# First group's token tiles in four buffers, ahead of the sample's state and the weights, and its transposes in six PSUM banks

## The chip, the cores and the metric

The kernel runs on all 8 cores of one Trainium2 chip. Each core runs the same program on its own data, and nothing is exchanged between them. The metric is the time of the slowest core in microseconds of the device. A profile records one execution; the rows below are of its slowest core, core 0.

## The reference

One step of a streaming encoder with one layer, in float32:

```python
h = layer_norm(x, ln_in_g, ln_in_b)
m, kb, vb, wkv, sh = token_mixer(h, pos, csh, cw, ck, cv, lp)
h = layer_norm(ALPHA * h + m, ln1_g[l], ln1_b[l])
f, cb = conv_ffn(h, cf, lp)
h = layer_norm(ALPHA * h + f, ln2_g[l], ln2_b[l])
...
def token_mixer(x, pos, shift_prev, wkv0, k_buf, v_buf, lp):
    p = x @ lp['w_in']
    # one part of p: windowed attention with rotary positions
    # other part: RWKV-7, with shift_prev as the row before the first
    #             and wkv0 as the state before the first
    mixed = jnp.concatenate([att.astype(x.dtype), rw_out], axis=-1) @ lp['w_out']
```

It is done for 4 new streams of 2048 frames (D_MODEL 2048, states zero) and for 8 running streams of 32 frames (the sample) with given attention caches, RWKV state `state_wkv` and shift row `state_shift`.

## The kernel before

Each core takes 2048 frames of a stream (its own 1024 and the 1024 that lead up to them) and one sample stream. The frames are worked on in four groups `gi` of 512, each of four token tiles of 128 frames by 2048 features.

The mixing stage is written out as a table of rounds, `ROUNDS`. Each engine walks the table in the same order and issues its own part of each step: L normalises a token tile, T transposes it into features by tokens, X and P project it onto the RWKV columns and prepare a unit of two heads, V solves the chunks, R runs the recurrence, Q normalises its output, A begins the attention. Then follow the rest of the attention, the output projection and the feed-forward part. Waits between engines are semaphores made by `Signals`: `inc` names an event, `need` waits for it. PSUM banks are handed out by `Ring`: `take` gives the next bank of a ring and the event that its last holder has been read.

The start, which the change touches, goes as follows.

SP (`sp_program`) loads token tile 0, then five small tensors that all count on one semaphore, `const_ld`: `cst` (constants, 480 KB), `vec` (vectors, 96 KB), `flag`, `carry["s"]` (the sample's shift row) and `S32["s"]` (the sample's RWKV state, 256 KB in 1024 rows of 64 values). Then it loads token tile 1. Group 0 has two buffers, `xt[0]` and `xt[1]`, used in turn: tile 2 waits until tile 0's normalised copy `xnb` is written, tile 3 for that of tile 1, and the sample's tile (`load_x(1, 4)`) for that of tile 2. The later groups have `xt[0]` alone.

POOL (`pool_program`) at the same time issues casting loads, float32 to bf16: two weight tiles of `w_rw` into `wsl`, the low-rank matrices `lwa`, `lg`, `lgb`, and two more weight tiles. It waits for nothing.

VectorE and ScalarE begin with a wait for `const_ld`. VectorE makes a few constants (L1613 to 1622). For each tile it then takes the statistics (`bn_stats`, L1590, `bn_aggr`, L1594), ScalarE makes the reciprocal deviation (L1210, L1212), VectorE the bias (L1597), and ScalarE writes the normalised copy `xnb` in bf16 in two halves (L1219). Tile n+1 starts on VectorE after the bias of tile n.

TensorE waits for all four `xnb`, and then makes, for each of the 16 columns `kc` of 128 features, four matmuls against the identity into one bank (`transposes`). The ring `IP` has two banks. ScalarE evicts the even columns (L1225), VectorE the odd ones (L1602), with scale and bias, into `hT`. When all 16 are there, the first projection starts (`inproj`, the low-rank columns `lor0`), and TensorE has no wait for the token tiles from then on.

`carry["s"]` is first used when group 1 begins its projections (L1667), `S32["s"]` when the sample's recurrence begins (L1329).

Of the kernel before, what the change touches and what calls it, by code (L numbers as in the profile page):

```python
# [382 lines left out]
def build(table):  # L383
# [74 lines left out]
    for nm, n in (("pIP", 1024), ("pPS", 512), ("pR", 512), ("pVA", 512), ("pVC", 512), ("pVB", 1024)):  # L458
# [2 lines left out]
           psum["pVB"][:, 0:512], psum["pVB"][:, 512:1024]]  # L461
    RINGS = {"IP": Ring(psb[0:2]), "PS": Ring(psb[2:3]), "R": Ring(psb[3:4]), "VA": Ring(psb[4:5]), "VC": Ring(psb[5:6]),
             "VB": Ring([psum["pVB"][:, :]]), "TT": Ring(psb[6:8]), "PJ": Ring(psb[2:3]), "RT": Ring(psb[3:5]), "SC": Ring([psum["pVB"][:, :], psum["pIP"][:, :]]), "all": Ring(psb)}
    TGM = GT + TS


# [50 lines left out]
    Os = at("Os", ars_at, [128, 8, TS])  # L517
    mid = Region(74688, 128992)
    xnb = [mid.take("xnb%d" % i, [128, D], BF16) for i in range(4)]
    xt = [mid.take("xt0", [128, D]), at("xt1", 202720, [128, D])]  # L520
    sig = sq = mid.take("sig_sq", [128, GT])
    cum = kkt = mid.take("cum_kkt", [128, GT])
    av = lt = mid.take("av", [128, GT])
# [148 lines left out]
    def ended(stage):  # L672
        return [("end", stage, e) for e in ENG]

    def hT_ready(gi):
        return [("hT", gi, 14), ("hT", gi, 15)] + ([("hTs",)] if gi == 1 else [])

# [71 lines left out]
    def pe_program(pe):  # L749
# [12 lines left out]

        def transposes(gi, i):
            for kc in range(4 * i, 4 * i + 4):
                pb, free = IP.take(("hp", gi, kc))
                for w in s.need("pe", *[("xnb", gi, n) for n in range(4)], *free): pe.wait_ge(*w)
                for n in range(4):
                    r_ = mm(pb[:, n * 128:(n + 1) * 128], xnb[n][:, kc * 128:(kc + 1) * 128], identb, True, True)
                r_.then_inc(*s.inc("pe_done", ("hp", gi, kc)))
# [426 lines left out]
    def act_program(act):  # L1196
# [8 lines left out]
        def normalised(gi, n, j):  # L1205
            rows = TS if n == 4 else 128
            mv = mvt[n % 2]
            if j == 2:
                for w in s.need("act", ("agg", gi, n)): act.wait_ge(*w)
                act.activation(mv[:rows, 2:3], mv[:rows, 1:2], AF.Ln, bias=LN_EPS, scale=1.0).then_inc(*s.inc("act_done", ("lnv", gi, n)))  # L1210
                for w in s.need("act", ("lnv", gi, n)): act.wait_ge(*w)
                act.activation(mv[:rows, 2:3], mv[:rows, 2:3], AF.Exp, scale=-0.5).then_inc(*s.inc("act_done", ("rstd", gi, n)))  # L1212
            elif j >= 3:
                before = [("hp", 0, 15)] if n == 4 else [("hp", gi - 1, 15)] if gi else []
                before += [("hps",)] if (gi, n) == (1, 0) else []
                c0 = 1024 * (j - 3)
                x_ = xt[n % 2 if gi == 0 else 0]
                for w in s.need("act", ("mv", gi, n), *before): act.wait_ge(*w)
                r_ = act.activation(xnb[n % 4][:rows, c0:c0 + 1024], x_[:rows, c0:c0 + 1024], AF.Identity, bias=mv[:rows, 3:4], scale=mv[:rows, 2:3])  # L1219
                r_.then_inc(*s.inc("act_done", ("xnb", gi, n) if j == 4 else ("xnb0", gi, n)))  # L1220

        def features(gi, i):
            for kc in (4 * i, 4 * i + 2):
                for w in s.need("act", ("hp", gi, kc), *([("spill", gi - 1)] if gi >= 2 else []), *([("kept",)] if gi == 2 else [])): act.wait_ge(*w)
                act.activation(hT[:, kc, 0:GT], IP.at(("hp", gi, kc))[:, :], AF.Identity, bias=vec[:, V_LNB + kc:V_LNB + kc + 1],  # L1225
                               scale=vec[:, V_LNG + kc:V_LNG + kc + 1]).then_inc(*s.inc("act_done", ("rd", ("hp", gi, kc)), ("hT", gi, kc)))

        def shifted(gi, nm, u):
# [92 lines left out]
        def recur(gi, h, c, hop):  # L1321
            K = (gi, h, c)
            smp = h == "S"
            if hop == 0:
                if c == 0:
                    p_ = rec_before(gi, h)
                    for w in s.need("act", ("dve_setup",), *(rec_done(*p_) if p_ else []), *state_before(gi, h)): act.wait_ge(*w)
                    if smp:
                        r_ = act.copy(Sb[:].rearrange("p a b i -> p (a b) i"), S32["s"][:])  # L1329
                    else:  # L1330
                        r_ = act.copy(Sb[:, 0, :, :], S32["p"][:, 4 * h:4 * h + 4, :])
                    r_.then_inc(*s.inc("act_done", ("Sb",) + K))
                ring = VA if smp else RINGS["R"]
                w_ = 512 if smp else 256
                for w in s.need("act", ("pX",) + K): act.wait_ge(*w)
                act.copy(Xb[:, 0:w_ // 64, :].rearrange("p h i -> p (h i)"), ring.at(("pX",) + K)[:, 0:w_]).then_inc(
                    *s.inc("act_done", ("Xb",) + K, ("rd", ("pX",) + K)))
            elif hop == 2 and (smp or c >= oc0(gi, 0)):
                for w in s.need("act", ("pO",) + K, *([] if smp else [("St",) + K])): act.wait_ge(*w)
                if smp:  # L1340
                    r_ = act.copy(Os[:, :, :], c3(VC.at(("pO",) + K)[:, 0:512], 8)[:, :, 0:TS])
                else:
                    r_ = act.copy(O_[h][:, :, c, :], c3(RINGS["R"].at(("pS",) + K)[:, 256:512], 4))
                r_.then_inc(*s.inc("act_done", ("O",) + K, ("rd", ("pO" if smp else "pS",) + K)))
# [225 lines left out]
    def dve_program(dve):  # L1570
# [8 lines left out]
        def normalised(gi, n, j):  # L1579
            rows = TS if n == 4 else 128  # L1580
            st, mv = stt_[n % 2], mvt[n % 2]
            if j < 2:
                x_ = xt[n % 2 if gi == 0 else 0]
                if j == 0:
                    i = [x[1:3] for x in FLAT if x[0] == "L" and x[3] == 0].index((gi, n))
                    order = [x[1:3] for x in FLAT if x[0] == "L" and x[3] == 0 and x[2] % 2 == n % 2]
                    i = order.index((gi, n))
                    for w in s.need("dve", ("xt", gi, n), *([("xnb",) + order[i - 1]] if i else [])): dve.wait_ge(*w)
                for i in (2 * j, 2 * j + 1):
                    r_ = dve.bn_stats(st[:rows, i * 6:(i + 1) * 6], x_[:rows, i * 512:(i + 1) * 512])  # L1590
                r_.then_inc(*s.inc("dve_done", ("bn", gi, n, j)))
                if j == 1:
                    for w in s.need("dve", ("bn", gi, n, 1)): dve.wait_ge(*w)
                    dve.bn_aggr(mv[:rows, 0:2], st[:rows, :]).then_inc(*s.inc("dve_done", ("agg", gi, n)))  # L1594
            elif j == 2:
                for w in s.need("dve", ("rstd", gi, n)): dve.wait_ge(*w)
                dve.scalar_tensor_tensor(mv[:rows, 3:4], mv[:rows, 0:1], -1.0, mv[:rows, 2:3], ALU.mult, ALU.mult).then_inc(*s.inc("dve_done", ("mv", gi, n)))  # L1597

        def features(gi, i):
            for kc in (4 * i + 1, 4 * i + 3):  # L1600
                for w in s.need("dve", ("hp", gi, kc), *([("spill", gi - 1)] if gi >= 2 else []), *([("kept",)] if gi == 2 else [])): dve.wait_ge(*w)
                dve.tensor_scalar(hT[:, kc, 0:GT], IP.at(("hp", gi, kc))[:, :], vec[:, V_LNG + kc:V_LNG + kc + 1],  # L1602
                                  vec[:, V_LNB + kc:V_LNB + kc + 1], ALU.mult, ALU.add).then_inc(*s.inc("dve_done", ("rd", ("hp", gi, kc)), ("hT", gi, kc)))

        def sample_in():
# [48 lines left out]
        def low_rank(gi, t):  # L1654
            if t == 0:
# [8 lines left out]
                    for w in s.need("dve", ("dve_setup",)): dve.wait_ge(*w)  # L1664
                r_ = dve.tensor_tensor(mc["p"][:], carry["p"][:], vec[:, V_MU:V_MU + NRW], ALU.mult)
                if gi == 1:
                    r_ = dve.tensor_tensor(mc["s"][:], carry["s"][:], vec[:, V_MU:V_MU + NRW], ALU.mult)  # L1667
                r_.then_inc(*s.inc("dve_done", ("mc", gi)))
                for w in s.need("dve", ("mc", gi)): dve.wait_ge(*w)
# [443 lines left out]
    def pool_program(pool):  # L2113
# [31 lines left out]
        def load_att(blks, *before):  # L2145

            for w in s.need("pool", *before): pool.wait_ge(*w)
            for blk in blks:
                pool.dma_start(out=wab[:, (blk + 1) % 5], in_=w_att[blk]).then_inc(*s.inc("wab_ld%d" % blk, ("wab", blk), by=16))

        for q in range(2):
            load_rw(q)
        for o_, i_ in ((lwa, lora_wa), (lg, lora_g), (lgb, lora_gb)):
# [140 lines left out]
    def sp_program(sp):  # L2294
        def load_x(gi, n, *before):
            rows = TS if n == 4 else 128
            i = n % 2 if gi == 0 else 0
            src = xsmp[0:rows, :] if n == 4 else xseq[gi * GT + n * 128:gi * GT + n * 128 + rows, :]
            for w in s.need("sp", *before): sp.wait_ge(*w)
            sp.dma_start(out=xt[i][:rows, :], in_=src).then_inc(*s.inc("xt_ld%d" % i, ("xt", gi, n), by=16))  # L2300

        load_x(0, 0)
        for o_, i_ in ((cst[:], consts[:, 0:960]), (vec[:], vecs), (flag[:], flag_d), (carry["s"][:], sshift_in), (S32["s"][:], swkv_in.rearrange("h p i -> p h i"))):
            sp.dma_start(out=o_, in_=i_).then_inc(*s.inc("const_ld", ("const_ld",), by=16))
        load_x(0, 1)
        load_x(0, 2, ("xnb", 0, 0))
        load_x(0, 3, ("xnb", 0, 1))
        load_x(1, 4, ("xnb", 0, 2))
        for n in range(4):
            load_x(1, n, ("xnb", 1, n - 1 if n else 4))  # L2310
        for gi in (1, 2):
# [293 lines left out]
```

## Time and profile before

| what | us |
|---|---|
| three timed runs | 2555.23, 2584.96, 2762.41 |
| their median | 2584.96 |
| the profiled execution | 2551.14 |
| its span on core 0 (slowest) and on core 7 (fastest) | 2549.6 and 2530.2 |
| TensorE busy on core 0 | 2129.4 |
| VectorE, ScalarE, GpSimd busy | 1370.5, 1085.5, 585.5 |

The span goes from the first to the last instruction of a core. PE is TensorE, PEld its weight loads, DVE VectorE, ACT ScalarE, POOL GpSimd, SP the queue of SyncE. An idle time stands in brackets with what ended it. The clock is the mean that TensorE was granted, as a share of full speed.

### The profile page before, as it was taken

The page shows a single profiled execution, that of the slowest core. Times are in us where ns is not written, and L with a number is a line of the kernel's source. Part 1 is how long each engine was busy: PE and PEld are TensorE (multiplying, and loading weights), DVE is VectorE, ACT ScalarE, POOL GpSimd, SP SyncE. Part 2 cuts the span into 40 slices and gives each one's busy share as a digit, 9 for nine tenths or more (in the row PEclk, how much of TensorE's full clock was granted, in tenths as well). Part 3 has the DMA queues.
Part 4 walks back from the last instruction along what each step waited for, and adds up shares of the span by engine and source line. Part 5 has one row for each costly group of instructions (what it writes and reads, how often), then busy time and mean ns, then how long its engine had stood idle before and what let it go on. Part 6 is the DMA issues. An engine that isn't in the chain of part 4 may idle for free.

```text
span 2549.6 us, 59609 instructions; the slowest of 8 cores (2530.2 to 2549.6 us)
## 1 busy us (share of the span) xinstructions
PE 2129.4 (84%) x23004; PEld 1274.4 (50%) x23196; DVE 1370.5 (54%) x2958; ACT 1085.5 (43%) x2119; POOL 585.5 (23%) x696
## 2 busy tenths in 40 slices
PE   1767777678787788888788986999999999999994
PEld 0334444445444344444344444666666666666662
DVE  2556566545565455644455348666631166665457
ACT  2666576555654455532356126333310033333124
POOL 0333234323332333322243330100001000001000
PEclk9888799878898888989785998999999999999997
DMA  5332344333432224240001432644334544444644
GB/s 126 84 76 44 73 88 93 68 84 68 84 60 43 51 52 78 42 113 1 12 11 26 67 56 48 108 73 71 65 63 75 95 75 72 73 73 66 105 84 144
DMA packets 62134, 177.90 MB, mean 70 GB/s; under 512 B 11968, under 2 KB 20832, under 8 KB 58880
## 3 DMA queue, kind: packets, MB, share of 16 engines
q0 software_dynamic: 41088, 139.15, 32.8%
q1 hardware_dynamic: 20768, 34.93, 4.1%
q8 instruction: 188, 3.08, 0.5%
q14 instruction: 90, 0.74, 0.1%
HBM read 300.40 MB, written 12.79 MB: 123 GB/s over the span
## 4 chain that ended last, share of the span: by engine, by line
PE 67%; DVE 12%; ACT 10%; issue 8%; DMA 2%; POOL 1%; DVEq 0%; ACTq 0%; SPq 0%; POOLq 0%
PE pIP L752 22%; PE pVB L752 10%; PE pPS L752 8%; PE pVA L752 6%; PE pVC L752 5%; PE pR L752 5%; PE pVA L753 3%; PE pVB L753 3%; PE pVC L753 2%; DVE WT L1765 2%; PE pR L753 1%; ACT WT L1313 1%; DMA S_s<-swkv_in 1%; ACT P L1420 1%; ACT VT L1318 1%
## 5 line engine op out<-in xcount | busy, mean ns | idle before, releaser
L752 PE MATMUL pIP<-hT,wsl 128*128 128x512 bf16 (+2 forms) x1675 | 371.3, 362 | 42.6 <-issue 18.6
L752 PEld LDWEIGHTS pIP<-hT,wsl 128*128 128x128 bf16 x1840 | 147.3, 103 | 208.0 <-issue 111.1
L752 PE MATMUL pIP<-h1T,wsl 128*128 128x354 bf16 (+1 forms) x1056 | 167.6, 317 | 20.6 <-ACT h1T L1486 20.6
L2139 POOL DMA_DIRECT2D wsl<-w_up x88 | 46.5, 531 | 550.1 <-PE pIP L752 188.9
L1765 DVE TENSOR_TENSOR WT<-pVB,WT 128x512 bf16<-128x512 f32 (+1 forms) x131 | 89.2, 681 | 148.8 <-PE pVB L753 135.6
L752 PE MATMUL pVB<-h1T,wsl 128*128 128x354 bf16 (+1 forms) x1056 | 165.7, 314 | 2.9 <-DVE acc L2034 2.9
L752 PEld LDWEIGHTS pIP<-h1T,wsl 128*128 128x128 bf16 x1056 | 103.2, 98 | 80.2 <-issue 21.5
L753 PE MATMUL pVA<-Lk,WT 64*64 64x64 bf16 (+1 forms) x2624 | 75.7, 199 | 80.9 <-ACT WT L1313 78.3
L752 PEld LDWEIGHTS pVB<-h1T,wsl 128*128 128x128 bf16 x1056 | 102.6, 97 | 60.8 <-issue 3.2
L753 PEld LDWEIGHTS pVA<-Lk,WT 64*64 64x64 bf16 (+1 forms) x2624 | 58.9, 112 | 141.8 <-issue 141.7
L2125 POOL DMA_DIRECT2D wsl<-w_rw x98 | 57.4, 588 | 269.4 <-PE pIP L752 186.7
L1310 ACT CAST Lk<-pVA 128x512 bf16<-128x512 f32 (+1 forms) x164 | 94.8, 578 | 53.1 <-PE pVA L753 52.3
L753 PE MATMUL pVB<-WT,Lk 64*64 64x128 bf16 (+2 forms) x3152 | 111.6, 214 | 2.9 <-DVE W L1742 1.2
L1313 ACT CAST WT<-pVB 128x512 bf16<-128x512 f32 (+1 forms) x131 | 76.2, 582 | 87.2 <-DVE WT L1765 80.6
L2143 POOL DMA_DIRECT2D wsl<-w_dn x64 | 34.2, 539 | 340.4 <-PE pVB L752 104.1
L2206 POOL TENSOR_TENSOR S_p<-St,PC 128x256 f32<-128x256 f32 x64 | 53.0, 829 | 254.8 <-DVE St L1796 219.4
L1505 ACT ACTIVATE acc<-pVA,cvb,cvw 128x352 f32<-128x352 f32 (+1 forms) x33 | 21.3, 645 | 202.8 <-PE pVA L752 178.6
L753 PEld LDWEIGHTS pVB<-WT,Lk 64*64 64x64 bf16 (+1 forms) x3152 | 88.7, 116 | 22.8 <-issue 22.5
L752 PE MATMUL pIP<-cb,xnb 128*128 128x128 bf16 (+1 forms) x272 | 34.1, 288 | 78.8 <-ACT xnb L1219 55.5
L752 PE MATMUL pVA<-h1T,wsl 128*128 128x354 bf16 (+1 forms) x528 | 84.7, 312 | 1.4 <-DVE acc L2034 1.4
L752 PE MATMUL pPS<-h1T,wsl 128*128 128x354 bf16 (+1 forms) x528 | 84.7, 312 | 0.0
L752 PE MATMUL pR<-h1T,wsl 128*128 128x354 bf16 (+1 forms) x528 | 84.7, 312 | 0.0
(535 smaller groups left out, 4913.5 us busy)
## 6 DMA issues: line engine op xcount, KB each, us to landing
wsl<-w_rw POOLq DMA_DIRECT2D x98, 512.0 KB, 5.5
wsl<-w_up POOLq DMA_DIRECT2D x88, 512.0 KB, 6.2
wsl<-w_dn POOLq DMA_DIRECT2D x64, 352.0 KB, 5.8
xt<-xseq SPq DMA_DIRECT2D x16, 1024.0 KB, 5.2
wsl<-w_out POOLq DMA_DIRECT2D x16, 512.0 KB, 6.1
wab<-w_att POOLq DMA_DIRECT2D x5, 1024.0 KB, 13.1
h1T<-w_dn POOLq DMA_DIRECT2D x12, 352.0 KB, 17.9
y_main<-RB SPq DMA_DIRECT2D x8, 352.0 KB, 2.3
```

Of the source, the lines that this page charges most:

```text
L752: return pe.matmul(out, lhsT, rhs, start=start, stop=stop)
L753: return pe.matmul(out, lhsT, rhs, start=start, stop=stop, tile_position=pos)
L1310: act.copy(Lk[k % 2][:, :, 0:C], c3(VA.at(("A", k) + K)[:, 0:512], NCH)[:, :, 0:C]).then_inc(*s.inc("act_done", ("L", k) + K, ("rd", ("A", ...
L1313: act.copy(WT[k % 2][:, :, 0, 0:C], c3(VB.at(("B", k) + K)[:, :], NCH)[:, :, 0:C]).then_inc(*s.inc("act_done", ("W", k) + K, ("rd", ("B", ...
L1318: act.copy(VTu[:, :, x, :], c3(VC.at(("tr", x) + K)[:, :], NCH)).then_inc(*s.inc("act_done", ("rd", ("tr", x) + K), *([("VTd",) + K] if x ...
L1420: act.activation(pf[:, i, 0:nk], pb[:, i * 256:i * 256 + nk], AF.Exp, bias=st["nm"][:, i:i + 1], scale=ATT_SCALE, accum_out=st["den"][:, i ...
L1505: act.activation(acc[:, 0:n], pb[:, 2:2 + n], AF.Identity, bias=cvb[:, ft:ft + 1], scale=cvw[:, ft, 2:3]).then_inc(*s.inc("act_done", ("cv ...
L1765: dve.tensor_tensor(dst, c3(VB.at(("B", k) + K)[:, :], NCH)[:, :, 64:64 + C], WT[(k - 1) % 2][:, :, 1, 0:C], ALU.add).then_inc(*s.inc("dve ...
L2125: pool.dma_start(out=wsl[q % NWB][:], in_=w_rw[tile_of(nm, u)]).then_inc(*s.inc("w_slot%d" % (q % NWB), ("wrw", q), by=16))
L2139: pool.dma_start(out=wsl[slot][:], in_=w_up[x[1]]).then_inc(*s.inc("w_slot%d" % slot, ("ld",) + x, by=16))
L2143: pool.dma_start(out=dst, in_=src).then_inc(*s.inc("w_slot%d" % slot if slot < NSLOT else "w_keep%d" % (slot - NSLOT), ("ld",) + x, by=16))
L2206: pool.tensor_tensor(st, St[:, 0:w_, :], b3(pc_, 64), ALU.mult).then_inc(*s.inc("pool_done", ("S32",) + K))
```

## The change

Group 0 gets four tile buffers: `xt2` and `xt3` lie where the first half's projected tensors come later. SP loads tile 0, `cst`, `vec`, `flag` and then tiles 1 to 3 without a wait. The sample's tile now waits for tile 0's normalised copy, and behind it come `carry["s"]` and `S32["s"]` on a semaphore of their own, `state_ld`, for which VectorE waits at L1667 and ScalarE at L1329. POOL waits for token tile 1 before its first weight load. The transposes of group 0 go round six banks in place of two, and the rings that own those banks start with the last columns as holders.

```diff
+    RINGS["T0"] = Ring(psb[0:6])
+    for nm, b_, kc_ in (("IP", 0, 12), ("IP", 1, 13), ("PS", 0, 14), ("R", 0, 15), ("VA", 0, 10), ("VC", 0, 11)):
+        RINGS[nm].held[b_] = ("hp", 0, kc_)
...
-    xt = [mid.take("xt0", [128, D]), at("xt1", 202720, [128, D])]
+    xt = [mid.take("xt0", [128, D]), at("xt1", 202720, [128, D]), at("xt2", 128992, [128, D]), at("xt3", 137184, [128, D])]
...
+    def turns(gi):
+        return RINGS["T0"] if gi == 0 else RINGS["IP"]
...
-                pb, free = IP.take(("hp", gi, kc))
+                pb, free = turns(gi).take(("hp", gi, kc))
...
-                x_ = xt[n % 2 if gi == 0 else 0]
+                x_ = xt[n if gi == 0 else 0]
...
                     if smp:
+                        for w in s.need("act", ("state_ld",)): act.wait_ge(*w)
                         r_ = act.copy(Sb[:].rearrange("p a b i -> p (a b) i"), S32["s"][:])
...
                 if gi == 1:
+                    for w in s.need("dve", ("state_ld",)): dve.wait_ge(*w)
                     r_ = dve.tensor_tensor(mc["s"][:], carry["s"][:], vec[:, V_MU:V_MU + NRW], ALU.mult)
...
+        for w in s.need("pool", ("xt", 0, 1)): pool.wait_ge(*w)
         for q in range(2):
             load_rw(q)
...
         load_x(0, 0)
-        for o_, i_ in ((cst[:], consts[:, 0:960]), (vec[:], vecs), (flag[:], flag_d), (carry["s"][:], sshift_in), (S32["s"][:], swkv_in.rearrange("h p i -> p h i"))):
+        for o_, i_ in ((cst[:], consts[:, 0:960]), (vec[:], vecs), (flag[:], flag_d)):
             sp.dma_start(out=o_, in_=i_).then_inc(*s.inc("const_ld", ("const_ld",), by=16))
-        load_x(0, 1)
-        load_x(0, 2, ("xnb", 0, 0))
-        load_x(0, 3, ("xnb", 0, 1))
-        load_x(1, 4, ("xnb", 0, 2))
+        for n in range(1, 4):
+            load_x(0, n)
+        load_x(1, 4, ("xnb", 0, 0))
+        for o_, i_ in ((carry["s"][:], sshift_in), (S32["s"][:], swkv_in.rearrange("h p i -> p h i"))):
+            sp.dma_start(out=o_, in_=i_).then_inc(*s.inc("state_ld", ("state_ld",), by=16))
```

## Rows read from the trace of the kernel before

**Rows 1.** Spans of the cores and mean granted TensorE clock.
```profile
core 0: 2549.6 us, clock 0.912
...
core 7: 2530.2 us, clock 0.922
```

**Rows 2.** Stretches: length, each engine's busy us (instructions), granted clock, DMA share, GB/s.
```profile
0.00:67.00 67.00, 8.91 (x64) 5.64 (x64) 19.31 (x43) 18.62 (x25) 4.04 (x11) 1.00 0.51 120
67.00:500.00 433.00, 313.97 (x6144) 192.44 (x6206) 248.73 (x588) 278.80 (x470) 158.03 (x172) 0.88 0.37 75
```

**Rows 3.** The chain in order of time, its first 200 us: start, length, what.
```profile
3.63 25.23 DMA S_s<-swkv_in
```

**Rows 4.** Timeline of the start: start, length, instruction, idle time before it and releaser.
```profile
28.95 0.23 DVE L1613 CAST cb<-cst 128x128 bf16<-128x128 f32 x1 [28.95 <-DMA S_s<-swkv_in]
...
35.30 2.47 DVE L1590 BATCH_NORM_STATS2 st<-xt 128x6 f32<-128x512 f32 x4
35.45 2.37 ACT L1219 ACTIVATE xnb<-xt,mv 128x1024 bf16<-128x1024 f32 x2 [0.36 <-DVE mv L1597]
...
42.95 2.47 DVE L1590 BATCH_NORM_STATS2 st<-xt 128x6 f32<-128x512 f32 x4 [3.96 <-DMA xt<-xseq]
...
46.85 2.47 DVE L1590 BATCH_NORM_STATS2 st<-xt 128x6 f32<-128x512 f32 x4 [0.21 <-DMA xt<-xseq]
...
53.15 1.01 PE L752 MATMUL pIP<-cb,xnb 128*128 128x128 bf16 x8 [53.15 <-ACT xnb L1219]
53.84 0.78 ACT L1225 ACTIVATE hT<-pIP,vec 128x512 bf16<-128x512 f32 x1 [0.83 <-PE pIP L752]
54.27 0.81 DVE L1602 TENSOR_SCALAR hT<-pIP,vec 128x512 bf16<-128x512 f32 x1 [3.73 <-PE pIP L752]
...
66.25 0.81 DVE L1602 TENSOR_SCALAR hT<-pIP,vec 128x512 bf16<-128x512 f32 x1 [0.84 <-PE pIP L752]
...
67.59 6.69 PE L752 MATMUL pIP<-hT,wsl 128*128 128x512 bf16 x21 [1.45 <-DVE mc_p L1665]
```

**Rows 5.** Timeline of the loads' issues on SP's and POOL's queues, 0 to 5 us.
```profile
1.06 0.38 SPq L2300 DMA_DIRECT2D xt<-xseq  x1
...
1.55 1.20 POOL L2125 DMA_DIRECT2D wsl<-w_rw  x2 [0.85 <-POOLq L384]
...
2.43 0.63 SPq L2304 DMA_DIRECT2D flagt<-flag  x1
...
4.32 10.38 SPq L2300 DMA_DIRECT2D xt<-xseq  x1
```

**Rows 6.** DMA issues of 0 to 2, 0 to 100, 4 to 6 us; KB, us to landing.
```profile
xt<-xseq SPq DMA_DIRECT2D x1, 1024.0 KB, 5.3
wsl<-w_rw POOLq DMA_DIRECT2D x1, 512.0 KB, 11.2
...
flagt<-flag SPq DMA_DIRECT2D x1, 0.5 KB, 14.9
...
wsl<-w_rw POOLq DMA_DIRECT2D x2, 512.0 KB, 22.1
```

**Rows 7.** Stretches of the loads: columns as in rows 2, last two DMA share, GB/s.
```profile
2.50:5.00 2.50, 0.00 (x0) 0.00 (x0) 0.00 (x0) 0.00 (x0) 2.50 (x6) 1.00 0.98 344
5.00:7.50 2.50, 0.00 (x0) 0.00 (x0) 0.00 (x0) 0.00 (x0) 0.40 (x1) 1.00 0.93 200
```

**Rows 8.** Timeline of TensorE's weight loads, one ahead of each matmul, first projection.
```profile
71.43 0.15 PEld L752 LDWEIGHTS pIP<-hT,wsl 128*128 128x128 bf16 x1 [0.28 <-issue]
71.74 2.04 PEld L752 LDWEIGHTS pIP<-hT,wsl 128*128 128x128 bf16 x10 [0.17 <-issue]
```

**Rows 9.** Timeline: first uses of the sample's tile, a low-rank matrix, the sample's state.
```profile
75.39 1.27 DVE L1590 BATCH_NORM_STATS2 st<-xt 32x6 f32<-32x512 f32 x2
...
76.97 0.37 PE L753 MATMUL pPS<-lor,lwa 64*128 64x512 bf16 x1 [2.69 <-ACT lor L1254]
...
621.77 0.62 ACT L1329 CAST Sb<-S_s 128x512 bf16<-128x512 f32 x1
```

More of the change, by code:

```diff
@@ L1224, in features @@
                 for w in s.need("act", ("hp", gi, kc), *([("spill", gi - 1)] if gi >= 2 else []), *([("kept",)] if gi == 2 else [])): act.wait_ge(*w)
-                act.activation(hT[:, kc, 0:GT], IP.at(("hp", gi, kc))[:, :], AF.Identity, bias=vec[:, V_LNB + kc:V_LNB + kc + 1],
+                act.activation(hT[:, kc, 0:GT], turns(gi).at(("hp", gi, kc))[:, :], AF.Identity, bias=vec[:, V_LNB + kc:V_LNB + kc + 1],
                                scale=vec[:, V_LNG + kc:V_LNG + kc + 1]).then_inc(*s.inc("act_done", ("rd", ("hp", gi, kc)), ("hT", gi, kc)))
@@ L1582, in normalised @@
             if j < 2:
-                x_ = xt[n % 2 if gi == 0 else 0]
+                x_ = xt[n if gi == 0 else 0]
                 if j == 0:
@@ L1601, in features @@
                 for w in s.need("dve", ("hp", gi, kc), *([("spill", gi - 1)] if gi >= 2 else []), *([("kept",)] if gi == 2 else [])): dve.wait_ge(*w)
-                dve.tensor_scalar(hT[:, kc, 0:GT], IP.at(("hp", gi, kc))[:, :], vec[:, V_LNG + kc:V_LNG + kc + 1],
+                dve.tensor_scalar(hT[:, kc, 0:GT], turns(gi).at(("hp", gi, kc))[:, :], vec[:, V_LNG + kc:V_LNG + kc + 1],
                                   vec[:, V_LNB + kc:V_LNB + kc + 1], ALU.mult, ALU.add).then_inc(*s.inc("dve_done", ("rd", ("hp", gi, kc)), ("hT", gi, kc)))
@@ L2296, in load_x @@
             rows = TS if n == 4 else 128
-            i = n % 2 if gi == 0 else 0
+            i = n if gi == 0 else 0
             src = xsmp[0:rows, :] if n == 4 else xseq[gi * GT + n * 128:gi * GT + n * 128 + rows, :]
```

## Prediction

> **What bounds the kernel now.** I read four views in this order, of which the last is the timeline. The spans of the cores first: the slowest is core 0 with 2549.6 us; the execution took 2551.14 us, so 1.5 us lie around the span [rows 1]. Then the table of stretches: TensorE is busy 8.9 of the first 67 us, and 314 of the next 433 [rows 2]. A change in loads can move little unless it works where TensorE has nothing to do, and that is the start. There the chain of work that ended last has one piece of 25.23 us, the sample's state (S_s) coming in, and ends it with the first VectorE instruction at 28.95 [rows 3, 4]. VectorE waits there for all five small loads, because they count on one semaphore, const_ld; the token tile itself had long landed (1.06 + 5.3 = 6.4 us) [rows 5, 6]. After that the start is a serial string: statistics of tile n, scale, normalised copy, statistics of tile n+1; then 16 transposes; then the first projection at 67.59 [rows 4]. Everything later hangs on that instant through the round table, so what is saved before it should be saved at the end.
>
> **State out of the constants' wait.** New SP order: tile 0, consts, vecs, flag, tiles 1 to 3. const_ld then needs three loads. consts and vecs carry 0.59 MB; the rate with only SP's queue moving was 344 GB/s [rows 7], so they follow tile 0 (6.4) after 1.7 us. The flag is 128 packets of 4 bytes. From its landing (2.43 + 14.9 = 17.3) to that of S_s (3.63 + 25.23 = 28.9), 11.5 us, came 1152 small packets between the weights' ones [rows 3, 5, 6]; that is 1.3 us for 128, and alone less: I take 0.4. Sum 8.5 us, VectorE's first instruction at 8.6. **Gain 28.95 - 8.6 = 20.3 us.** Bounds: not before tile 0 (6.4, gain 22.5), and not after the flag's landing of now, 17.3, with weights beside it (gain 11.5). I take the near end, since POOL's new wait keeps the weights out until tile 1 has landed.
>
> **Four tiles in four buffers.** Now tile 2 waits for buffer 0 and tile 3 for buffer 1; VectorE sat idle 3.96 and 0.21 us for them [rows 4]. With own buffers both waits should go: **gain 4.2 us**, if the data is there. VectorE would ask for tile 1 at 6.35 us after its first instruction (35.30 - 28.95), for tile 2 at 10.0 (42.95 - 3.96 - 28.95) and tile 3 at 13.7 [rows 4]: 15.0, 18.6 and 22.3. One tile is 1.05 MB, at the same 344 GB/s 3.1 us; behind the flag they land at 11.6, 14.7 and 17.8. POOL issues its first weight at 11.6. Today its loads, issued from 1.55, join between 5.0 and 7.5: the rate falls from 344 to 200 GB/s at the same DMA share [rows 5, 7]. So they would join near 15.1, with 2.7 us of tile 3 still to come; at half the rate it lands at 20.4, 1.9 us early. SP's own queue could hold them back too: the issue of tile 1 took 10.38 us, with 1664 packets asked for ahead of it [rows 5]; ahead of tile 3 there are now 768, so I expect none of that. Bounds: gain 4.2, or, if the rest of tile 3 goes at a quarter of the rate (25.9), 3.6 less.
>
> **What is moved past what.** POOL's wait has seven loads behind it (four weights, three low-rank matrices) and nothing else that is due: its first arithmetic comes after the first projections. At the present landing times, 11.2 us for the first weight and 22.1 for the last two, which stand five issues of 0.6 us behind it [rows 5, 6], they would land at 22.9 and near 37; the first projection wants the first weight at about 37, and the low-rank matrices 9.4 us later (76.97 against 67.59) [rows 4, 9], ahead of the second weight. Cost nothing; the cover is 14 us, and a first weight later than that is paid one for one. SP's wait for tile 0's copy now stands ahead of the sample tile, the shift row and S_s. That copy ends 8.9 us after VectorE's first instruction (35.45 + 2.37 - 28.95) [rows 4], so they are issued near 17.5, and even at S_s's 25.2 us of now are in by 43; S_s is first used at 621.8, the shift row in group 1, and the sample's tile at 75.4, which comes to 43 when all moves up; but that tile is the first of the three and a quarter of a token tile [rows 9]: cost nothing. The two added waits on state_ld (VectorE in group 1, ScalarE at 622) find it long met: nothing, and no gain either.
>
> **Six banks for the transposes.** With two banks TensorE idles until an eviction frees one. The first two columns of transposes were evicted from 53.84 (ScalarE) and from 54.27 (VectorE): 0.43 us for one column of four matmuls when the bank is free [rows 4]. All sixteen then need 15 x 0.43 = 6.45 us from the first to the last eviction, against 66.25 - 53.84 = 12.4 now [rows 4]. **Gain 6.0 us.** VectorE's eight evictions take 0.81 each, so they just keep pace: with a faster TensorE the last would start 0.43 + 7 x 0.81 = 6.1 us after the first, which caps the gain at 6.3. Lower bound 0, if evictions and not banks set the pace.
>
> **TensorE's clock.** The first projection began at the lower level: one 512-column matmul each 0.43 us (0.15 + 0.28, 1.2 GHz) from 67.59 to 71.7, ten of them, then one each 0.20 (2.04 for 10, 2.4 GHz) [rows 4, 8]. The transposes before it were broken by waits. In the new kernel they are back to back for 6.9 us, and 1.3 us idle follow. TensorE had worked back to back from 67.59 when its clock rose, so I expect the projection to begin at the upper level: **gain 10 x 0.21 = 2.1 us**, bounds 0 and 2.1. The granted clock in the row of 0 to 67 us is 1.00 [rows 2], so nothing is taken off there. The Trainium skill, TensorE: Matmul & The Clock Gate, section "Part 4: PE-mode transpose", says that the full clock doesn't engage in transpose mode; these transposes are plain matmuls with the identity, and by that rule applied to them the last term would be 0 and the total 2.1 us less.
>
> **Sum.** 20.3 + 4.2 + 6.0 + 2.1 = 32.6 us. The first transpose should start at 28.6 (8.6 + 53.15 - 28.95 - 4.2), the last eviction at 35.8, the first projection at 37.1. Against the profiled execution: 2551.1 - 32.6 = 2518.5 us. The timed runs were 2555.2, 2585.0 and 2762.4, all above it; their lowest by 4 us. I predict 2521 for a timed run, 1.3% less than the profiled or the lowest run before.
>
> **Rivals.** *The data is late* (12%): the start is bound by bytes, not by the wait. For it: DMA engines were at a share near 1 from 2.5 to 7.5 us [rows 7], and the change reorders bytes, it removes none. Against: the tiles' 4.2 MB at 344 GB/s are 12.2 us. Price: const_ld at 17.3 costs 8.8 us and tile 3 another 3.6; gain 20, 2531 us. The Trainium skill, DMA: Bandwidth & Descriptors, section "Queues, rings and completion order", has each DMA engine alternate between the queues that have work, packet by packet; that is a way in which weights could slow tile 3 after all.
>
> *The clock takes it back, slower than before* (6%): one chip, eight cores; an idle start may be what lets the later stages have their clock. Place: the stretches after 67 us, where core 0 was granted 0.88 [rows 2]. Price from two cores of this execution: core 0 at 0.912 took 2549.6, core 7 at 0.922 took 2530.2, so 0.010 is worth about 19 us [rows 1]. A fall of 0.017 eats the gain; from there on the kernel is slower, at 0.030 by 25 us (2576). Against: 30 us of idling are 1.2% of the span, and the grant was 1.00 only while TensorE idled.
>
> *The clock gives more* (11%): the same relation upwards; 0.010 more adds 19 us, 2502, just at 2%.
>
> *The six banks do nothing* (6%): the pace is that of evictions or of TensorE's waits; 6.0 us less, and the projection starts cold: 2529. It would show as two columns in each 1.6 us, as now.
>
> **How the numbers follow.** The forecast has 65%. Its own range, from the bounds above, is a gain of 11.5 to 35.1 us, with 0.3% of spread: 2508 to 2548. The range must reach some way to the timed runs shown, whose middle one lies 34 us over the profiled execution, and to the stronger clock: 2500 to 2560. About 2% is what a measurement of this kernel tells from no change. The forecast, late data and idle banks lie within it: 83%; of the clock giving more, I count 10% beyond it (runs that spread as those of before help there); of the clock taking back, 3% beyond on the other side. That makes 0.10, 0.87 and 0.03.
>
> **What the next profile would show.** Right: VectorE's first instruction near 8.6 us and released by the flag, no DMA wait before the four statistics, transposes from 28.6 with evictions 0.4 to 0.5 us apart, the first projection at 37 with matmuls 0.21 us apart from its start, and from there every row some 32 us earlier. Wrong: a DMA wait ahead of the first projection, a mean granted clock of core 0 away from 0.912 by more than 0.005, or a shift of the start that the attention or the feed-forward stage no longer has.

## Result, and the profile after

| | before | after |
|---|---|---|
| timed runs, median (lowest) | 2554.2 (2546.4) us, 20 runs | 2529.2 (2518.8) us, 20 runs |
| profiled execution | 2551.14 us | 2524.19 us |
| slowest core | core 0, 2549.6 us | core 6, 2522.6 us |

The ratio is 0.990, with a 95% interval of 0.988 to 0.991: 26.3 us saved (22.5 to 29.9), 1.0%. In some executions of these kernels the cores of one die are granted a lower clock and the time is up to 9% longer (4 of the 20 before, 7 of the 20 after); the medians in the table hold them, the ratios and the means over several executions leave them out. The forecast was a gain of 32.6 us and a time of 2521; the measured time lies 8 us over that and inside the range, and the gain lies 6 us under the forecast, clear of its interval.

The cores of the kernel after, to be held against [rows 1]:
```profile
core 0: 2520.3 us, clock 0.914
...
core 7: 2515.3 us, clock 0.916
```
The mean granted clock of all cores is 0.913 to 0.918, where it was 0.912 on core 0 and 0.922 on core 7. Core 7, the fastest before, lost some clock, and core 0, the slowest before, gained a little. The table of stretches, with the columns of [rows 2], cut now at the new first projection:
```profile
0.00:37.00 37.00, 6.15 (x64) 6.00 (x64) 18.17 (x42) 18.33 (x25) 4.06 (x11) 1.00 0.92 215
37.00:500.00 463.00, 343.33 (x6519) 208.13 (x6521) 262.46 (x619) 296.40 (x511) 162.85 (x179) 0.86 0.36 77
```
TensorE still does its 64 transposes there, but the stretch is 37 us and not 67; the DMA engines are now at a share of 0.92 in it, not 0.51. From the chain of work that ended last, the piece that stands where S_s stood [rows 3] (start, length, what):
```profile
2.44 7.54 DMA flagt<-flag
```
The timeline of core 0's start, which answers to [rows 4, 5]:
```profile
3.79 1.64 SPq L2310 DMA_DIRECT2D xt<-xseq  x3
10.08 0.23 DVE L1621 CAST cb<-cst 128x128 bf16<-128x128 f32 x1 [10.08 <-DMA flagt<-flag]
...
11.51 2.46 DVE L1598 BATCH_NORM_STATS2 st<-xt 128x6 f32<-128x512 f32 x4
14.00 1.20 POOL L2134 DMA_DIRECT2D wsl<-w_rw  x2 [13.30 <-DMA xt<-xseq]
...
16.42 2.47 DVE L1598 BATCH_NORM_STATS2 st<-xt 128x6 f32<-128x512 f32 x4
...
20.06 2.47 DVE L1598 BATCH_NORM_STATS2 st<-xt 128x6 f32<-128x512 f32 x4
...
23.70 2.48 DVE L1598 BATCH_NORM_STATS2 st<-xt 128x6 f32<-128x512 f32 x4
...
30.00 1.01 PE L759 MATMUL pIP<-cb,xnb 128*128 128x128 bf16 x8 [30.00 <-ACT xnb L1226]
30.69 0.78 ACT L1232 ACTIVATE hT<-pIP,vec 128x512 bf16<-128x512 f32 x1 [0.83 <-PE pIP L759]
...
36.85 0.81 DVE L1610 TENSOR_SCALAR hT<-pR,vec 128x512 bf16<-128x512 f32 x1
...
37.77 4.44 PEld L759 LDWEIGHTS pIP<-hT,wsl 128*128 128x128 bf16 x22 [1.79 <-issue]
37.80 4.91 PE L759 MATMUL pIP<-hT,wsl 128*128 128x512 bf16 x22 [1.65 <-DVE mc_p L1673]
```
SP hands out tiles 1 to 3 in 1.64 us, where the issue of tile 1 alone took 10.38. VectorE begins at 10.08 instead of 28.95, released by the flag, and none of its four rows of statistics has a DMA behind it: the waits of 3.96 and 0.21 us are gone. First to last eviction is 36.85 - 30.69 = 6.16 us instead of 12.4. For the first projection I go by its first weight load, because the record of its first matmul is missing on some cores (x21 in [rows 4], x22 here): on core 0 before, that load stood in the same view as
```profile
67.17 0.14 PEld L752 LDWEIGHTS pIP<-hT,wsl 128*128 128x128 bf16 x2 [1.31 <-issue]
```
so the projection starts 29.4 us earlier (67.17 to 37.77). Term by term: 18.87 (first VectorE instruction), 4.28 (from there to the first transpose, 24.20 to 19.92) and 6.25 (evictions), together 29.40; the last step, from the last eviction to the projection, is 0.92 in both.

Where the 30 us went afterwards I read from landmarks, each as a mean over the eight cores, since single cores scatter. The first projection is its first weight load; group 1 starts with VectorE's copy `hs<-hT`; the last projection is the start of the last `pIP<-hT,wsl` matmul; the attention begins with the first `pIP<-wab,hs` matmul. The rows e1 to e9 are the experiments described below. Times in us from the start of each core's span; "before" has two profiles.

| | first projection | group 1 starts | last projection | first attention matmul | end | last projection to attention |
|---|---|---|---|---|---|---|
| before | 68.3 | 281.2 | 1083.0 | 1134.8 | 2542.2 | 51.8 |
| before, again (e8) | 68.7 | 282.1 | 1085.5 | 1137.2 | 2543.5 | 51.7 |
| after | 38.1 | 248.8 | 1054.1 | 1107.9 | 2516.0 | 53.8 |
| e1, banks only | 62.5 | 273.6 | 1078.6 | 1131.7 | 2538.2 | 53.1 |
| e2, two banks | 44.1 | 257.4 | 1064.2 | 1115.8 | 2523.2 | 51.6 |
| e3, weights at once | 48.7 | 260.7 | 1065.9 | 1119.2 | 2526.3 | 53.3 |
| e5, four empty instructions | 38.0 | 250.9 | 1056.4 | 1108.1 | 2515.8 | 51.7 |
| e6, early statistics | 33.6 | 246.4 | 1053.0 | 1106.9 | 2514.2 | 53.9 |
| e7, state first | 44.6 | 256.8 | 1062.5 | 1115.2 | 2521.9 | 52.7 |
| e9, all three | 33.1 | 244.9 | 1048.1 | 1099.8 | 2507.2 | 51.7 |

Against the mean of the two befores, the gain is 30.4 us at the first projection (68.5 to 38.1), 32.9 where group 1 starts, 30.2 at the last projection, 28.1 at the attention and 26.9 at the end. The forecast's 32.6 are complete only once the first projection has run, since one of its terms lies inside it. So the start gave what was forecast, and 6 us of it went missing later. One profile is one execution; over all executions behind the ratios the mean span of the eight cores is 2543.5 us for the kernel before (25 executions, timed beside the experiments) and 2516.0 for the kernel after (13), a gain of 27.5, so the missing part is not an accident of this profile. 2.0 to 2.1 us of that fall in one short stretch, the last column. Its idle time on core 4, from the timeline of TensorE:
```profile
1066.52 0.63 PE L760 MATMUL pVA<-Lk,WT 64*64 64x64 bf16 x16 [1.26 <-ACT WT L1320]
1066.94 0.24 PE L760 MATMUL pVB<-WT,Lk 64*64 64x64 bf16 x1
1069.39 0.63 PE L760 MATMUL pVB<-WT,Lk 64*64 64x64 bf16 x15 [2.21 <-issue]
```
A group of sixteen matmuls without any wait among them stops after the first for 2.21 us, and the idle time is "issue": no engine and no transfer that the profile shows ended it. Summed over the stretch it is 0.0 to 2.5 us by core after (0.0, 1.4, 2.2, 0.8, 2.5, 1.1, 1.7, 1.1), and at most 0.7 before.

### The profile page after: what moved, and what is told of

It reads as the page before. It is cut to its first block, busy times and chain, and to the rows that moved or that the text cites. A ratio compares the mean times of both kernels' runs of the same rounds, so it can differ in the third digit from the quotient of the medians.

```text
span 2522.6 us, 59798 instructions; the slowest of 8 cores (2510.9 to 2522.6 us)
## 1 busy us (share of the span) xinstructions
PE 2149.1 (85%) x23196; PEld 1271.8 (50%) x23196; DVE 1370.2 (54%) x2958; ACT 1086.1 (43%) x2119; POOL 584.9 (23%) x696
## 4 chain that ended last, share of the span: by engine, by line
PE 68%; DVE 12%; ACT 9%; issue 7%; DMA 1%; POOL 1%; DVEq 0%; ACTq 0%; SPq 0%; POOLq 0%
PE pIP L759 22%; PE pVB L759 10%; PE pPS L759 9%; PE pVA L759 6%; PE pVC L759 5%; PE pR L759 5%; PE pVA L760 3%; PE pVB L760 3%; PE pR L760 2%; PE pVC L760 2%; DVE WT L1774 2%; ACT WT L1320 1%; ACT P L1428 1%; DMA wsl<-w_rw 1%; DVE mn L1907 1%
## 5 line engine op out<-in xcount | busy, mean ns | idle before, releaser
L759 PE MATMUL pIP<-hT,wsl 128*128 128x512 bf16 (+2 forms) x1840 | 403.1, 364 | 23.0 <-DMA wsl<-w_rw 12.8
L759 PE MATMUL pVC<-h1T,wsl 128*128 128x354 bf16 (+1 forms) x528 | 85.3, 314 | 0.0
```

The lines of the kernel that those rows point to most:

```text
L759: return pe.matmul(out, lhsT, rhs, start=start, stop=stop)
```

## The experiments

**e1: six banks alone, on the kernel before.**
```diff
+    RINGS["T0"] = Ring(psb[0:6])
+    for nm, b_, kc_ in (("IP", 0, 12), ("IP", 1, 13), ("PS", 0, 14), ("R", 0, 15), ("VA", 0, 10), ("VC", 0, 11)):
+        RINGS[nm].held[b_] = ("hp", 0, kc_)
...
+    def turns(gi):
+        return RINGS["T0"] if gi == 0 else RINGS["IP"]
...
-                pb, free = IP.take(("hp", gi, kc))
+                pb, free = turns(gi).take(("hp", gi, kc))
...
```


> The kernel before with nothing but the six banks for group 0's transposes. My theory (banks set the pace, 6 us; then the first projection starts at the upper clock level, 2 us): first transpose where it was (53 to 55 us), the last eviction about 7 us after it instead of 13, the first projection near 61.5 on core 0 with matmuls 0.21 us apart, 8 us less in all (0.3%). Rival A (evictions set the pace anyway): projection at 67.6, no change. Rival B (banks help, the clock does not): 6 us, first ten matmuls still 0.43 us apart. The stretch from the last projection to the first attention matmul, 51.8 us before and 53.8 after: if the six banks cause the 2 us, 53.8 here; if not, 51.8.

Timeline of core 0 (first transposes, then weight loads and matmuls of the first projection):
```profile
55.56 1.01 PE L758 MATMUL pIP<-cb,xnb 128*128 128x128 bf16 x8 [55.56 <-ACT xnb L1225]
...
63.32 4.44 PEld L758 LDWEIGHTS pIP<-hT,wsl 128*128 128x128 bf16 x22 [1.92 <-issue]
63.56 4.69 PE L758 MATMUL pIP<-hT,wsl 128*128 128x512 bf16 x21 [1.99 <-DVE mc_p L1671]
```
First transpose to first weight load of the projection is 7.76 us, against 14.02 before (67.17 - 53.15); in the mean of the cores it is 7.76 in each kernel with six banks and 14.03 in each with two. The weight loads run 0.20 us apart (4.44 for 22) from the first one on, on all eight cores, where before the first ten went 0.43 apart [rows 8]. By the landmarks the gain is 6.0 us at the first projection and 8.1 at group 1: the banks' 6.0 and the clock's 2.1 are both there. The timed ratio is 0.9975 (0.996 to 0.999), 6.4 us (2.8 to 9.7), where I had expected 8. The profile's end has 4.7 (7.0 in the mean of eight executions), and the stretch before the attention is 53.1, not 51.8: the late loss comes with the banks, without the new load order.

**e2: the change without its six banks.**
```diff
-    RINGS["T0"] = Ring(psb[0:6])
...
-        return RINGS["T0"] if gi == 0 else RINGS["IP"]
+        return RINGS["IP"]
```


> The changed kernel with the transposes back in two banks. My theory: first transpose at 30 us as in the changed kernel, first projection near 44 and its first ten matmuls 0.43 us apart, 8 us slower than the changed kernel, so about 18 us faster than before. Rival A (banks idle): first projection at 38, as fast as the changed kernel.

Timeline of core 0; the last two rows are weight loads of the first projection:
```profile
29.75 1.01 PE L756 MATMUL pIP<-cb,xnb 128*128 128x128 bf16 x8 [29.75 <-ACT xnb L1223]
31.35 1.06 PE L756 MATMUL pIP<-cb,xnb 128*128 128x128 bf16 x8 [0.59 <-ACT hT L1229]
...
43.78 0.14 PEld L756 LDWEIGHTS pIP<-hT,wsl 128*128 128x128 bf16 x2 [1.31 <-issue]
...
47.61 0.15 PEld L756 LDWEIGHTS pIP<-hT,wsl 128*128 128x128 bf16 x1 [0.28 <-issue]
```
Two columns in each 1.6 us, TensorE idle about 0.5 between pairs, and the projection starts at the lower level: the loads are 0.43 apart until 47.6. It is at 44.1 in the mean, 6.0 later than with six banks, and the end is 7.2 later, near the 8 expected. The timed ratio is 0.991 (0.989 to 0.993). The stretch before the attention is back at 51.6 and no core idles there for "issue" over 0.3 us.

**e3: POOL's wait taken out; weights are issued at 1.56 us as before.**
```diff
-        for w in s.need("pool", ("xt", 0, 1)): pool.wait_ge(*w)
```


> The changed kernel without POOL's wait, so the weights' loads are issued from 1.5 us. My theory (bytes ahead of the flag matter): the flag lands near 16 to 17 us instead of 10, the first projection near 44, 6 to 7 us slower than the changed kernel. Rival (the wait does nothing, since the queue of SP goes first anyway): VectorE's first instruction at 10, same time. Rival C (later weights cost something further on, at 100 us and after): here part of the 4 us that the changed kernel lost after 250 us comes back.

```profile
17.39 0.23 DVE L1621 CAST cb<-cst 128x128 bf16<-128x128 f32 x1 [17.39 <-DMA flagt<-flag]
...
33.45 2.47 DVE L1598 BATCH_NORM_STATS2 st<-xt 128x6 f32<-128x512 f32 x4 [2.39 <-DMA xt<-xseq]
...
47.60 4.45 PEld L759 LDWEIGHTS pIP<-hT,wsl 128*128 128x128 bf16 x22 [1.48 <-issue]
```
The timeline of core 0 shows the flag at the landing it had in the kernel before (17.3), the fourth tile 2.39 us late, and the first projection 9.8 us later than in the changed kernel, of which 7.31 are the flag's and 2.39 the tile's. I had expected 6 to 7 us, from the flag alone. The timed ratio is 0.992 (0.989 to 0.994), and group 1 starts 11.9 us later. The one line of POOL's wait is worth a third of what the start gained. By the Trainium skill, DMA: Bandwidth & Descriptors, section "Queues, rings and completion order", an engine alternates between the queues with work packet by packet; the rows agree as far as they go: 128 packets of 4 bytes land at 17.4 beside weights and at 10.0 without.

**e4: only the state moved out of the constants' wait (two tile buffers, two banks, POOL's wait kept).**
```diff
-    xt = [mid.take("xt0", [128, D]), at("xt1", 202720, [128, D]), at("xt2", 128992, [128, D]), at("xt3", 137184, [128, D])]
+    xt = [mid.take("xt0", [128, D]), at("xt1", 202720, [128, D])]
...
-        for n in range(1, 4):
-            load_x(0, n)
-        load_x(1, 4, ("xnb", 0, 0))
+        load_x(0, 1)
+        load_x(0, 2, ("xnb", 0, 0))
+        load_x(0, 3, ("xnb", 0, 1))
+        load_x(1, 4, ("xnb", 0, 2))
```


> Only the loads' order: state and shift row behind the tiles on their own semaphore, POOL waits for tile 1; two tile buffers and two banks as before. My theory: VectorE's first instruction at 10 instead of 29; tiles 2 and 3 now come while the weights do, so each of the two waits is longer than the 3.96 and 0.21 us of before, by 2 to 4 us; first projection at 50 to 55 us, 13 to 19 us less than before. Rival (the tiles' waits are hidden or unchanged by the weights): first projection at 48.7.

There is no ratio for this kernel; only its start is read, on core 0, whose mean granted clock was 0.923. Timeline of core 0:
```profile
10.43 0.23 DVE L1618 CAST cb<-cst 128x128 bf16<-128x128 f32 x1 [10.43 <-DMA flagt<-flag]
...
30.62 2.47 DVE L1595 BATCH_NORM_STATS2 st<-xt 128x6 f32<-128x512 f32 x4 [10.16 <-DMA xt<-xseq]
...
35.63 2.47 DVE L1595 BATCH_NORM_STATS2 st<-xt 128x6 f32<-128x512 f32 x4 [1.31 <-DMA xt<-xseq]
...
55.96 0.14 PEld L756 LDWEIGHTS pIP<-hT,wsl 128*128 128x128 bf16 x2 [1.31 <-issue]
```
The waits for buffers did not stay at 4.2 us, they became 10.16 + 1.31 = 11.5, where I had expected each to grow by 2 to 4, and the projection comes at 55.96, just behind the 50 to 55 expected. Tiles 2 and 3 are now asked for when VectorE is early and the held-back weights have just been let go, and they travel beside these. Against e2, with the same banks, the projection is 12.2 us later: 11.5 for the tiles and 0.6 for the flag. With two buffers, then, the move of the state with POOL's wait gives 11.2 us (67.17 - 55.96), not 20: the parts don't add up one by one.

**e5: four empty instructions at TensorE's start.** The compiled stream of TensorE is four waits shorter with six banks (1857 against 1861) and has the same matmuls; this puts the length back and changes nothing else.
```diff
+        for _ in range(4):
+            pe.nop()
```


> The changed kernel with four empty instructions at the start of TensorE's stream. The six banks save four wait instructions there, so all later instructions of TensorE stand four places earlier in its stream; with the four the places are those of before. In the kernels with six banks the stretch from the last projection to the first attention matmul is 53.1 to 53.8 us (mean of eight cores), in those with two banks 51.4 to 51.8, and the difference shows as idle time of TensorE in the middle of a group of matmuls, put down to issue. Theory (the place in the stream decides where TensorE waits for its instructions): the stretch is 51.6 here, the issue idle in it is gone, total 1 to 2 us under the changed kernel. Rival (it is the earlier time, or the banks' holders): 53.8 as in the changed kernel.

Timeline of TensorE on core 4, the kind of group that stopped for 2.21 us above:
```profile
1055.93 0.44 PE L760 MATMUL pVB<-WT,Lk 64*64 64x64 bf16 x16
```
It is whole, and the "issue" idle of the stretch is at most 0.3 us on every core. The stretch is 51.7 us, as before the change, 2.1 less than after. The start is the same (38.0). The end is not 1 to 2 us earlier, as expected, but the same (2515.8 against 2516.0), since group 1 starts 2.1 us later in this profile (250.9 against 248.8). There is no ratio here either; the lowest of its four timed runs is 2526.2.

**e6: early statistics, all tiles ahead of the constants, VectorE's set-up behind the statistics.**
```diff
-        load_x(0, 0)
+        for n in range(4):
+            load_x(0, n)
         for o_, i_ in ((cst[:], consts[:, 0:960]), (vec[:], vecs), (flag[:], flag_d)):
...
-        for w in s.need("dve", ("const_ld",)): dve.wait_ge(*w)
+        def set_up():
+            for w in s.need("dve", ("const_ld",)): dve.wait_ge(*w)
...
+                    if (gi, u, k) == (0, 3, 2):
+                        set_up()
...
-        for w in s.need("pool", ("xt", 0, 1)): pool.wait_ge(*w)
+        for w in s.need("pool", ("xt", 0, 3)): pool.wait_ge(*w)
```


> The changed kernel, with the tiles ahead of the constants too: SP loads tiles 0 to 3 and then consts, vecs and flag; VectorE takes the statistics from the first tile's landing on and makes its constants after the last tile's bias, beside ScalarE's last normalised copy; ScalarE waits for the constants only at its first eviction; POOL waits for tile 3. Theory (the string of statistics starts at const_ld and for nothing else): statistics of tile 0 at 6.5 us instead of 11.5 to 12, later tiles in time, first transpose near 24.5 instead of 30, total 5 to 6 us under the changed kernel. Rival (data is late then): waits for tiles 2 or 3 ahead of their statistics, or the constants late ahead of the first transpose, gain under 3 us.

```profile
6.49 2.48 DVE L1597 BATCH_NORM_STATS2 st<-xt 128x6 f32<-128x512 f32 x4 [6.49 <-DMA xt<-xseq]
...
17.98 1.20 POOL L2136 DMA_DIRECT2D wsl<-w_rw  x2 [17.28 <-DMA xt<-xseq]
...
25.00 1.01 PE L759 MATMUL pIP<-cb,xnb 128*128 128x128 bf16 x8 [25.00 <-ACT xnb L1226]
```
The timeline of core 0: the statistics start when tile 0 has landed, and no wait for data follows. The first transpose is 5.0 us earlier than in the changed kernel, the mean first projection 4.5. The timed ratio to the kernel before is 0.987 (0.986 to 0.989), 2.3 thousandths under that of the change, and the two intervals overlap barely. The end of this one profile has only 1.8 of the 4.5 us, but it was the slowest of the five executions behind the ratio: in their mean the eight cores' span is 2510.3 us, 5.7 under the changed kernel's 2516.0, inside the 5 to 6 that I had expected. The stretch before the attention is 53.9 with 0.8 to 2.7 us of "issue" idle.

**e7: the state back among the constants, the rest of the change kept.**
```diff
-        for o_, i_ in ((cst[:], consts[:, 0:960]), (vec[:], vecs), (flag[:], flag_d)):
+        for o_, i_ in ((cst[:], consts[:, 0:960]), (vec[:], vecs), (flag[:], flag_d), (carry["s"][:], sshift_in), (S32["s"][:], swkv_in.rearrange("h p i -> p h i"))):
```


> The changed kernel with the shift row and the sample's state back among the constants, ahead of tiles 1 to 3 and on const_ld. It tells the state's own bytes from its packets waiting their turn between the weights'. Theory (the 1152 small packets were slow because weights ran beside them, and here POOL's wait keeps those away): VectorE's first instruction at 13 to 15 us, all else 3 to 5 us later than in the changed kernel. Rival (the state's packets are slow by themselves): VectorE's first instruction at 20 us or later.

```profile
4.37 3.16 SPq L2308 DMA_DIRECT2D xt<-xseq  x3
...
16.38 0.23 DVE L1620 CAST cb<-cst 128x128 bf16<-128x128 f32 x1 [16.38 <-DMA S_s<-swkv_in]
```
VectorE starts 6.3 us later than in the changed kernel (16.38 against 10.08), where I had expected it at 13 to 15 us: the 1152 small packets take 6.3 us when no weights travel with them, and took 11.5 beside weights [rows 3, 6]. Nearly half of the cost laid to the state was that of the weights beside it. SP's issue shows the same: three tiles behind all 1152 packets take 3.16 us here, where one took 10.38 beside the weights [rows 5]. One run was timed, at 2529.1 us.

**e8: the kernel before once more**, with no edit, as a measure of what two profiles of one kernel differ by.

> The kernel before, unchanged, for a second profile of its stages. The changed kernel and three experiments all lie 3 to 5 us nearer to the first profile of before at the last projection (1083.0 us, mean of eight cores) than at the start of group 1 (281.2). Theory (that profile of before ran this stretch, 801.8 us, a little fast, by the clock it was granted): here it is 803 to 806 us. Rival (an earlier start is really given back there): 802 again.

It ran in 2553.6 us. The landmarks agree within 0.5 us at the first projection and 0.1 in the stretch before the attention (51.8 and 51.7), but by 2.5 us at the last projection and 1.3 at the end. From group 1 to the last projection it took 803.4 us against 801.8.

**e9: all three, early statistics, four empty instructions, and ScalarE's table loaded at once** by a dummy operation ahead of its first wait.
```diff
+        for _ in range(4):
+            pe.nop()
...
+        act.activation(rs[:, 0:1], nc.const_aps.tensor(1.0, [128, 1], F32), AF.Ln, bias=LN_EPS, scale=1.0)
```


> The kernel of the early statistics with two more edits: the four empty instructions of TensorE, and one small logarithm of a constant ahead of ScalarE's first wait, so that the table load of 1.28 us comes before the first statistics are done. Theory: the first transpose 1.2 us earlier than with the early statistics alone (25.9 on the mean of eight cores, so 24.7), unless tile 3, which landed at 17.3 to 18.5 us there and would now be asked for at 17.4, holds it back by up to 1 us; the stretch from the last projection to the first attention matmul 51.7 instead of 53.9; in all 8 us under the changed kernel, ratio to before 0.987. Rival (both are hidden elsewhere): as the early statistics, ratio as measured there, 0.9874, stretch 53.9.

```profile
1.05 1.28 ACT L1394 ACT_TABLE_LOAD   x1 [1.05 <-PEq L384]
...
6.71 2.47 DVE L1600 BATCH_NORM_STATS2 st<-xt 128x6 f32<-128x512 f32 x4 [6.71 <-DMA xt<-xseq]
...
11.56 2.47 DVE L1600 BATCH_NORM_STATS2 st<-xt 128x6 f32<-128x512 f32 x4 [1.15 <-DMA xt<-xseq]
```
The table load has left the path. In the changed kernel it stood behind the first statistics:
```profile
14.42 1.28 ACT L1217 ACT_TABLE_LOAD   x1 [14.42 <-DVE mv L1602]
```
But VectorE now arrives 1.15 us ahead of tile 1, so on the cores' mean only 0.5 us of it are left at the first projection. The stretch before the attention is 51.7 again, without "issue" idle over 0.3. The end of the profile is 2507.2, 35.7 us under the befores and 8.8 under the change. The timed ratio is 0.987 (0.985 to 0.989), 34 us, the lowest of all kernels here; from e6 it can't be told apart in the timed runs.

## Why the prediction came out as it did

1. *The state's landing bounds the start.* Right. The chain's piece of 25.23 us is gone and the flag stands in its place. The size was 18.9 us and not 20.3. I had the flag land at 8.5; it landed at 9.98 (2.44 + 7.54). The share of the DMA engines is near 1 all the way, but the rate is lower than the 344 GB/s that I took from [rows 7] for 2.5 to 5 us; the same kind of row of the kernel after (last two columns share and GB/s):
```profile
2.50:5.00 2.50, 0.00 (x0) 0.00 (x0) 0.00 (x0) 0.00 (x0) 0.00 (x0) 1.00 0.94 282
5.00:7.50 2.50, 0.00 (x0) 0.00 (x0) 0.00 (x0) 0.00 (x0) 0.00 (x0) 1.00 0.96 234
7.50:10.00 2.50, 0.00 (x0) 0.00 (x0) 0.00 (x0) 0.00 (x0) 0.00 (x0) 1.00 0.91 258
```
   POOL's first weight went out at 14.0 for 11.6, for the same reason.
2. *The weights stay out of the way.* Right, and worth more than I gave it: e3 prices POOL's wait at 10 us. The prediction called POOL's wait a cost of nothing and used it only to choose the near ends of its bounds; it is a gain of its own. Without it the rival "the data is late" comes true, flag at 17.4 and fourth tile late, at 9.8 us where I had priced it 12.4. The cover held: in the changed kernel no weight is waited for at the first projection.
3. *Four buffers give 4.2 us.* Right in the changed kernel, where both waits are gone (4.28). But the term was taken from the old load order. Once the state is out and the weights are held, two buffers cost 11.5 (e4). The sum was right since all parts were made together.
4. *Six banks give 6.0 us.* Right: 6.25 on core 0, and 6.27 in the mean of the cores (14.03 - 7.76), on the old kernel and on the new alike. VectorE closed the stretch, as the cap said, though not with the cap's 0.81 us each: its last evictions are back to back, 0.72 us apart, behind one wait of 0.46 us for TensorE.
5. *The first projection starts at the upper clock level, 2.1 us.* Right, and shown from both sides by e1 and e2: loads 0.20 us apart from the start with six banks, 0.43 for the first ten or so without. With six banks the upper level is there from the start on 7 of 8 cores after and on all 8 in e1, and on none with two. (Over all profiles it is 52 of 56 cores with six banks and 0 of 32 with two; the four exceptions begin with about eight matmuls at the lower one.) The Trainium skill, TensorE: Matmul & The Clock Gate, section "Part 4: PE-mode transpose", says that the full clock doesn't engage in transpose mode. Applied to these plain matmuls with the identity it would have made the term 0. The weight loads of the transposes themselves show the rise, one column of four in 0.47 us up to 34.97, and 0.27 after TensorE had worked back to back from 30.00:
```profile
34.55 0.47 PEld L759 LDWEIGHTS pVC<-cb,xnb 128*128 128x128 bf16 x4
...
35.49 0.27 PEld L759 LDWEIGHTS pPS<-cb,xnb 128*128 128x128 bf16 x4
```
6. *What is saved before the first projection is saved at the end.* This is the step that failed. The forecast's 32.6 us are there where group 1 starts (32.9), and 26.9 are left at the end. 2.1 us of the 6 are lost between the last projection and the attention, where TensorE stands idle with nothing that the profile shows to end it ("issue"). The attention thus has 28.1 of the 32.9 left, which is one of the signs that the prediction named for being wrong. That the 2.1 go with the six banks is shown: all five kernels with six banks and no empty instructions (after, e1, e3, e6, e7) have 52.7 to 53.9 us there, with "issue" idle of up to 2.5 to 3.3 on their worst core; those with two banks or with four empty instructions (before twice, e2, e5, e9) have 51.6 to 51.8. That the cause is the place of the instructions in the stream, shifted by the four missing waits, follows from e5, which alters nothing else on any engine. The traces say more about the place. I number TensorE's instructions in their order there, each matmul, each weight load and each wait as one. The weight load of the matmul held back is number 29627 on every core that stops there, in all five kernels. And of all "issue" idle ahead of matmuls in a trace (pieces over 0.25 us, mean of the cores), 12.0 of 13.6 us before and 14.3 of 16.0 us after stand where the number of the weight load leaves 186 or 187 when divided by 256. So nearly all of them come at one place in 256, whatever instruction stands there, and each kernel has some; why number 29627 costs nothing when four more instructions stand ahead of it is not shown. e9 beside e6 says the same (51.7 against 53.9), with one edit more. The other 4 us go between group 1 and the last projection (2.7) and after the attention's start (1.2). There e2 loses as much as the change (4.2 against 2.7), e9 nothing (36.8 us gained at group 1, 36.2 at the last projection), and two profiles of the same kernel differ by 1.6 and 1.1. Over all executions behind the ratios, with the gain at group 1 still from one profile each, what is missing at the end beyond that stretch is 3.3 us in the change, but -0.3 to 1.8 in e1, e2, e3, e6 and e9. No experiment ties the 3.3 to a part of the change, and it stays open.
7. *The clock.* No core's mean granted clock left 0.913 to 0.918. Core 0 went from 0.912 to 0.914, under the 0.005 that I had set as a sign. Neither clock rival came in at its size. But some clock may have been lost: over all executions and cores the mean is 0.9147 after and 0.9176 before, and taking 30 us at a clock of 1.00 out of the start explains only 0.0010 of that. The relation between clock and time holds among the cores of the kernel before, with 16 us per 0.010 for the 19 of the prediction, and by it the other 0.0019 are worth 3 us, the size of what stays open in 6. That is an argument and not a proof: e2 kept 0.9175 and 23.3 of its 24.3 us, as it would have it, but e9 fell to 0.9140 and kept 35.0 of 36.8.

## What to carry to other kernels

A small load that shares a semaphore with others is waited for together with the slowest of them: put what is needed late on a semaphore of its own and issue it late, and hold the big weights on their queue until the first data has landed (here 10 of the 30 us at the start), if no data that is due goes out after them. Price such parts together, since the worth of a buffer changes with the load order around it (4.2 us in the old order, 11.5 in the new). Then follow the gain by landmarks averaged over the cores, before crediting it to the end: a stretch that got slower by 2 us on most cores is seen there, and in no total.

## What the runs showed of the hardware

- TensorE can stop between two matmuls that have no wait: here for 0.8 to 2.2 us at a time on seven of eight cores of the changed kernel, 3.34 at most in e7. Four empty instructions at the start of its stream remove the stop there (2.21 us on core 4; 53.8 to 51.7 us for the stretch in the mean), not those elsewhere. Of such idle time in whole traces, 12.0 of 13.6 us before and 14.3 of 16.0 us after stand at one place in 256 of its stream.
- The state's and shift row's 1152 packets, none above 256 bytes, take 6.3 us of SP's queue by themselves and 11.5 beside the weights (e7, [rows 3, 6]); 128 packets of 4 bytes still land 7.5 us after their issue with only the tiles and the constants around them.
- SP's issue of three further tiles took 1.64 us behind the flag's 128 small packets and 3.16 behind the state's as well (e7); with the weights' loads under way one tile behind them took 10.38 [rows 5].
